# Past loop of a hybrid encoder block: three-product fp16 projection, rows turned by DMA, sums and loads reordered

## The chip, the cores and the metric

One Trainium2 chip, all 8 cores, one launch. Each core owns 512 of the 4,096 frames and runs the same program on its own inputs. The metric is the device time in microseconds of the slowest core.

## What is computed

A pre-normalised block: one combined input projection feeds three head groups, whose gated outputs are concatenated, projected and added to the input, and a last RMSNorm follows.

```python
h = rms_norm(x, g_norm)
gq, gk, gv, gz, g_lr, sq, sk, sv, sz, xq, xz = split(h @ w_in)       # D = 1024 inputs
log_a = log_sigmoid(g_lr @ w_a2 + b_a) / 16                           # decay of the gated linear attention
# A) gated linear attention, chunks of 64 frames, with a state carried over the whole sequence
b = cumsum(log_a, within the chunk); k_dec = k * exp(b_end - b)
state = exp(b_end) * state + k_dec.T @ v                              # scan over all chunks before
o = (q k_dec.T) v + (q * exp(b_end)) @ state_before
# B) sliding-window attention (128 frames, rotary on a quarter, sinks)
# C) cross attention into 256 memory rows: kv = rms_norm(mem, g_mem) @ w_mem_kv
x = x + concat(o_g * silu(gz), o_s * silu(sz), o_x * silu(xz)) @ w_out
return rms_norm(x, g_final)
```

A core doesn't wait for the cores before it: it works out the state that reaches its first frame itself. State before = sum over past frames of k_dec times v, and v is linear in x, so the kernel sums G = x^T k_dec over past tiles (1024 x 256) and multiplies by the value weights once.

## The kernel before

All engine programs are written out by hand, with semaphores; each engine runs its own list in order, and SP issues every DMA. Tiles have 128 rows (`P`), the width of x is 8 blocks of 128 (`KD`). Three stages follow one another.

**Set-up.** SP issues constants, the first past tiles, the weights `w_pk` (272 columns: `gk` and the low-rank columns), `wa2`, positions and the memory tensors (L475 to L489). VectorE (DVE) scales `w_pk` by the norm's gain (L1384) and finds its greatest entry (L1388), turns the memory rows (`memory_turned`, L1255), works out the rotary angles by 28 small steps one behind the other (L1410 to L1435), and the memory keys (L1274). TensorE (PE) projects past tiles 0 and 1, computes memory keys and values (`memory_keys`, `memory_values`) and the halo tile's projection (`halo_project`, `kv_ps<-scratch,x_in`).

**The past loop.** `for i in range(1, NEAR)`, `NEAR = 15`, over tiles of 128 past frames, the nearest first. A tile goes through these steps: SP loads it by rows (`past_load`, into `x_p`) and, from a second input that the host has transposed, turned (`past_load_turned`, into `xT_p`: `hT_hi` or `hT_lo`). ScalarE (ACT) squares the rows (`past_square`, L809), DVE takes the mean (`past_mean`, L1282), GpSimd (POOL) the power -0.5 (`past_pow`, L620). ACT writes the fp16 high half of the scaled rows (`past_high`, L821), DVE the low half (`past_low`, L1290), into `x_split`. PE projects the turned fp32 tile: 8 products with `w_pk` in fp32, in two halves (`past_project`, `past_project_rest`). DVE scales the low-rank columns (`past_low_rank`, L1299), PE turns them (`past_lrT`, L1972), DVE copies them (L1306), PE makes z (`past_z`), ACT its logarithm (`past_log`, L840 to L844), DVE `la` (`past_la`, L1313 to L1320), PE the cumulated sum (`past_cum`), ACT the decay (`past_decay`, L851) and the keys (`past_key`, L832), DVE the decayed keys in fp16 halves (`past_kdec`, L1338 to L1342) and the row that the next tile starts from (`past_nearer`, L1328). PE adds the tile to G in PSUM: 24 fp16 products of 256 columns in four parts (`past_sum`). Iteration i holds the sum of tile i-1, the decay path of tile i and the projection of tile i+1:

```python
past_sum(i - 1, 0); past_lrT(i); past_sum(i - 1, 1); past_z(i)
past_sum(i - 1, 2); past_sum(i - 1, 3)
past_project(i + 1); past_cum(i); past_project_rest(i + 1)
```

Beside it ACT and DVE prepare the seven groups of input weights, three iterations a group: magnitudes of a group (ACT, `magnitudes`, L787), a scale (`group_bound`, `group_scale`, L1180 to L1195), fp16 high halves (ACT `split_high` L800, DVE `split_high` L1203) and low halves (DVE `split_low`, L1213). SP loads each group whole (`raw_load`, L451), 2 MB.

**The core's own four tiles** (from 160 us on): projections with fp16 halves, attention, output. Their code does not change but for the name of a buffer.

## Time and profile before

| | |
|---|---|
| median of 3 runs | 417.84 us (417.81 to 418.12) |
| the profiled execution | 418.09 us |
| its span, slowest core (core 4) | 416.4 us (other cores 412.6 to 414.8) |
| busy in the span | PE 386.2, DVE 268.5, ACT 217.0, POOL 50.1 us |
| granted TensorE clock, core 4 | 0.991 |
| HBM traffic of a core | 48.92 MB read, 2.10 MB written |

The profile is one execution. A row of a timeline gives start, duration, engine, line, operation and the tensors (out<-in), how often it repeats, and in brackets the idle time before it with what ended it. Matmul ends are modelled, so the distance between starts is the surer number. An fp32 product of this kernel shows as two records.

### The profile page before, as it was taken

To read this page: it belongs to the slowest core of one execution; us is meant where nothing else is said; L and a number is where in the kernel's file an instruction comes from. 1 tells how busy PE (TensorE), PEld (TensorE's weight loads), DVE (VectorE), ACT (ScalarE), POOL (GpSimd) and SP (SyncE) were. 2 spreads that over 40 slices of the span, in tenths; PEclk is the share of its full clock that TensorE was granted. 3 is DMA by queue.
4 is the path that set the end of the run, shared out by engine and by line. 5 is a ranking of instruction groups with operands and counts; after the bars stand their busy time and mean duration, and the time that the engine had idled before them with its cause. 6 is when DMAs were issued, how large, how long until landed. Compare 5 with 4: busy or idle time off the path is not lost.

```text
span 416.4 us, 7033 instructions; the slowest of 8 cores (412.6 to 416.4 us)
## 1 busy us (share of the span) xinstructions
PE 386.2 (93%) x2509; PEld 241.9 (58%) x2509; DVE 268.5 (64%) x677; ACT 217.0 (52%) x388; POOL 50.1 (12%) x118
## 2 busy tenths in 40 slices
...
DMA packets 9978, 51.53 MB, mean 124 GB/s; under 512 B 1345, under 2 KB 1362, under 8 KB 7634
## 3 DMA queue, kind: packets, MB, share of 16 engines
q1 hardware_dynamic: 9938, 51.03, 35.8%
...
q14 instruction: 18, 0.15, 0.1%
HBM read 48.92 MB, written 2.10 MB: 123 GB/s over the span
## 4 chain that ended last, share of the span: by engine, by line
PE 75%; DVE 11%; issue 7%; ACT 3%; DMA 2%; POOL 1%; DVEq 0%; SPq 0%; POOLq 0%; ACTq 0%
PE proj L1877 51%; PE score L1877 10%; PE turn L1877 4%; PE decay_ps L1877 3%; PE kv_ps L1877 2%; DMA w_pk<-w_past 2%; DVE W L1213 1%; PE turn L2254 1%; PE score L2099 1%; PE turn L1972 1%; PE turn L1886 1%; ACT decay L851 1%; PE turn L2276 1%; DVE decay L1338 1%; DVE W L1290 1%
## 5 line engine op out<-in xcount | busy, mean ns | idle before, releaser
L1877 PE MATMUL proj<-W,hT_hi 128*128 128x512 f16 (+1 forms) x448 | 125.7, 365 | 0.0
L1877 PE MATMUL proj<-W,hT_lo 128*128 128x512 f16 (+1 forms) x224 | 81.7, 365 | 0.0
L1877 PEld LDWEIGHTS proj<-W,hT_hi 128*128 128x128 f16 x448 | 42.3, 98 | 44.6 <-issue 3.1
L1877 PE MATMUL proj<-w_pk,hT_hi 128*128 128x272 f32 x128 | 34.7, 420 | 10.2 <-DVE w_pk L1384 10.2
L1877 PEld LDWEIGHTS proj<-W,hT_lo 128*128 128x128 f16 x224 | 21.9, 98 | 23.2
L1877 PEld LDWEIGHTS proj<-w_pk,hT_hi 128*128 128x128 f32 x128 | 25.5, 206 | 15.4 <-issue 10.2
L1877 PE MATMUL turn<-w_pk,hT_lo 128*128 128x272 f32 x112 | 28.1, 394 | 0.0
L620 POOL TENSOR_TENSOR small<-small 128x1 f32<-128x1 f32 x15 | 12.7, 848 | 121.7 <-DVE small L1282 121.7
L1877 PE MATMUL proj<-W 128*128 128x512 f16 x120 | 26.6, 379 | 0.0
L1213 DVE SCALAR_TENSOR_TENSOR W<-scratch,small,W 128x512 f16<-128x512 f32 (+1 forms) x40 | 25.8, 685 | 0.0
L1358 DVE SCALAR_TENSOR_TENSOR gates<-tanh_z,proj 128x512 f32<-128x512 f32 (+1 forms) x12 | 7.2, 598 | 25.7 <-ACT tanh_z L878 25.7
L878 ACT ACTIVATE tanh_z<-proj,small 128x512 f32<-128x512 f32 (+1 forms) x12 | 7.4, 616 | 30.9 <-PE proj L1877 30.8
L1877 PE MATMUL score<-gqk,W 128*128 128x256 f16 x168 | 22.5, 273 | 0.9 <-issue 0.7
L1877 PEld LDWEIGHTS turn<-w_pk,hT_lo 128*128 128x128 f32 x112 | 20.5, 191 | 4.0 <-issue 0.3
L809 ACT ACTIVATE tanh_z<-gates 128x1024 f16<-128x1024 f32 x15 | 15.6, 1041 | 10.4 <-DMA gates<-x_past 10.4
L787 ACT ACTIVATE W<-scratch,small 128x1365 f32<-128x1365 f32 (+3 forms) x15 | 19.8, 1318 | 0.5
L1877 PEld LDWEIGHTS proj<-W 128*128 128x128 f16 x120 | 11.5, 98 | 13.8 <-issue 0.6
L1877 PEld LDWEIGHTS score<-gqk,W 128*128 128x128 f16 x168 | 15.2, 98 | 6.8 <-DVE gqk L1342 4.2
L800 ACT ACTIVATE W<-scratch,small 128x512 f16<-128x512 f32 (+1 forms) x25 | 15.5, 670 | 6.4 <-DVE small L1191 6.4
L994 ACT ACTIVATE x_hi<-W 128x512 f16<-128x512 f32 x8 | 5.0, 626 | 25.6 <-DVE W L1624 19.9
L1877 PE MATMUL score<-W 128*128 128x256 f32 x64 | 15.9, 409 | 2.5 <-DVE memT_k L1274 2.5
L1877 PE MATMUL proj<-W,w_pk 128*128 128x512 f32 x40 | 17.9, 597 | 0.0
...
## 6 DMA issues: line engine op xcount, KB each, us to landing
...
gates<-x_past SPq DMA_DIRECT2D x15, 512.0 KB, 5.1
...
hT_hi<-x_past_t SPq DMA_DIRECT2D x8, 512.0 KB, 4.0
...
hT_lo<-x_past_t SPq DMA_DIRECT2D x7, 512.0 KB, 7.1
...
```

Source lines behind the costliest of these rows:

```text
L620: g.tensor_tensor(p_rs[:, i % 2:i % 2 + 1], p_ms[:, i % 2:i % 2 + 1], minus_half[:, 0:1], ALU.pow)\
L787: a.activation(junk, raw_rooms[RAW[g][0]][:, begin:end], ACT.Abs, scale=g_top, accum_out=w_parts[:, g, part:part + 1]).then_inc(s["w_sum_s ...
L800: a.activation(w_hi(g)[:, k, :], raw(g)[:, k, :], ACT.Copy, scale=block_scale(g, k))\
L809: a.activation(square_junk, x_p[i % 2], ACT.Square, accum_out=p_ss[:, i % 2:i % 2 + 1])\
L851: a.activation(decay[:], cum_ps, ACT.Exp).then_inc(q["dec"], 1)
L878: a.activation(tanh_z[:, 0:width], ps[:, cols], ACT.Tanh, scale=unscale_half[:, g:g + 1])\
L994: a.activation(y_junk[:, cols], y[t][:, cols], ACT.Square, scale=D ** -0.5, accum_out=y_ss[:, 2 * t + h:2 * t + h + 1]).then_inc(s["y_ss"], 1)
L1213: v.scalar_tensor_tensor(out=w_lo(g)[:, k, :], in0=raw(g)[:, k, :], scalar=block_scale(g, k), in1=w_hi(g)[:, k, :], op0=ALU.mult, op1=ALU. ...
L1290: v.scalar_tensor_tensor(out=buf[:, 1, :], in0=x_p[i % 2], scalar=p_rs[:, i % 2:i % 2 + 1], in1=buf[:, 0, :], op0=ALU.mult, op1=ALU.subtra ...
L1338: v.tensor_tensor(decay[:], k_p[:, i % 2, :], decay[:], ALU.mult).then_inc(q["kdec"], 1)
L1358: v.scalar_tensor_tensor(out=gates[:, n.p, at:at + width], in0=tanh_z[:, 0:width], scalar=1.0, in1=ps[:, cols], op0=ALU.add, op1=ALU.mult) ...
L1877: return t_.matmul(o, lhsT=l, rhs=r, start=first, stop=last)
```

## The change

The past projection becomes fp16 from tile 2 on (`WHOLE = 2`): `w_pk` is split into fp16 high and low halves in place by DVE (`split_past`, 16 instructions of 272 columns, block 0 into `gv`), and a tile's projection is three products per block (high*high, high*low, low*high), 24 of 272 columns in place of 8 fp32 ones. Its stationary operand is no longer loaded turned from HBM: for tiles 2 to 14 SP issues a DMA transpose from SBUF to SBUF (`past_turn`), from the fp16 halves that `past_high` and `past_low` have written, 128 x 2048 elements into `hT_hi` or `hT_lo`. Those halves now exist three iterations ahead of the sum that reads them, in five rotating buffers. `past_key` is gone from the loop: `past_kdec` reads the projection from PSUM. In iteration i the sum of tile i-1 stays, z and the cumulated sum are those of tile i+1, the projection that of tile i+2, high and low halves of i+3, squares and mean of i+4. Tile 1's decay path and tile 2's projection move ahead of the loop. Groups are loaded in quarters of 512 KB (`raw_quarters`) strewn between the past tiles. The rotary angles go to DVE's start (one multiplication in place of eight, the frequencies by POOL memsets), their sines to ACT's start, and the position load is SP's second. The memory rows' squares come ahead of the first decay on ACT. Low halves of GV's blocks 6 and 7 move into the loop.

```diff
+WHOLE = 2
...
-        split_buf = lambda i: 2 if i == 0 or i >= NEAR else i % 2
+        x_split = [halves_of(W[:, GOFF[GZ]:GOFF[GZ] + D]), halves_of(W[:, GOFF[GZ] + D:GOFF[GZ] + 2 * D]), halves_of(x_in[:, 1, :]),
+                   x_halves, halves_of(W[:, GOFF[GZ] + 3 * D:GOFF[GZ] + 4 * D])]
...
             def past_load_turned(i):
 
+                sp.dma_start(xT_p[i], x_past_t[i]).then_inc(xT_past_in[i], 16)
+
+            def past_turn(i):
+
                 b, q = xT_buf(i), past
-
                 if i > NEAR:
                     sp.wait_ge(q["ps"], i)
                 elif i == NEAR:
                     sp.wait_ge(s["x_hi_s"], 1)
                     sp.wait_ge(s["x_lo_s"], 1)
-                elif i >= 2:
+                else:
                     sp.wait_ge(q["ps"], i - 1)
-                sp.dma_start(xT_p[b], x_past_t[i]).then_inc(xT_past_in[b], 16)
+                sp.wait_ge(q["xhi"], i + 1)
+                sp.wait_ge(q["xlo"], i + 1)
+                sp.dma_start(xT_halves[b].rearrange("p a k r -> p (a k) r"), x_split[split_buf(i)].rearrange("p a d -> p (a d)"),
+                             transpose=True).then_inc(xT_past_in[b], 16)
 
...
+            raw_quarters(SQ, 0, 1)
+            past_load(3)
+            raw_quarters(SQ, 1, 2)
...
+            for i in range(2, NEAR):
+                past_turn(i)
+                if i + 2 < NEAR:
+                    past_load(i + 2)
+                if i == 2:
+                    sp.wait_ge(s["halo"], HALO_PS)
+                    sp.dma_start(x_in[:, 0, :], x[0:P, :]).then_inc(x_in_s[0], 16)
+                    raw_quarters(SQ, 2, 3)
+                if i == 3:
...
+                if i == 4:
+                    raw_quarters(GQK, 0, 2)
+                if i == 5:
+                    raw_quarters(GQK, 2, 3)
+                if i == 6:
+                    raw_quarters(GQK, 3, 4)
                 if i == 7:
...
+                if i == 8:
                     split_through(sp, KVL)
-                    raw_load(XQZ)
+                    raw_quarters(XQZ, 0, 2)
+                if i == 9:
...
-                wait(act, q["G"], i - 1)
-                a.activation(x_split[split_buf(i)][:, 0, :], x_p[i % 2], ACT.Copy, scale=p_rs[:, i % 2:i % 2 + 1])\
+                if i == 4:
+                    act.wait_ge(s["mem_pe"], MEM_VALUES_PS)
+                wait(act, q["G"], i - 1 if i >= NEAR else i - 4)
...
+                past_decay(i)
+                if i + 3 < NEAR:
+                    past_high(i + 3)
+                if i == NEAR - 2:
+                    x_high(Tile(0, 0))
                 if i == NEAR - 1:
...
+            def split_past(k0, k1):
+
+                if k0 == 0:
+                    dve.wait_ge(past["ps"], WHOLE)
+                    step(v.tensor_scalar(past_w_scale, past_rec, W_UP, None, ALU.mult))
+                    step(v.tensor_scalar(past_lr_un, past_pow, 1.0 / W_UP / X_UP, None, ALU.mult))
+                for k in range(k0, k1):
+                    halves = w_pk_halves(k)
+                    v.tensor_scalar(halves[:, 0, :], w_pk[:, k, :], past_w_scale, None, ALU.mult).then_inc(s["wpk_s"], 1)
+                    dve.wait_ge(s["wpk_s"], KD + 2 * k + 1)
+                    v.scalar_tensor_tensor(out=halves[:, 1, :], in0=w_pk[:, k, :], scalar=past_w_scale, in1=halves[:, 0, :],
+                                           op0=ALU.mult, op1=ALU.subtract).then_inc(s["wpk_s"], 1)
...
+                if i < WHOLE:
+                    dve.wait_ge(q["k"], i + 1)
+                    v.tensor_tensor(decay[:], k_p[:, i % 2, :], decay[:], ALU.mult).then_inc(q["kdec"], 1)
+                else:
+                    v.scalar_tensor_tensor(out=decay[:], in0=past_ps(i)[:, 0:GLA_KW], scalar=PAST_K_UP / X_UP / W_UP,
...
+            past_low(0)
             past_mean(1)
-            past_low(0)
-            past_kdec(0)
+            past_low_rank(1)
+            split_past(0, 2)
             past_nearer(0)
             memory_row_means()
+            split_past(2, 4)
+            past_low(1)
+            past_lrT(1)
             memory_row_scales()
+            past_kdec(0)
+            split_past(4, 6)
             memory_keys()
+            past_mean(2)
+            split_past(6, 8)
+            past_la(1)
+            past_low(2)
+            past_mean(3)
+            past_low(3)
+            group_bound(KVL)
+            group_scale(KVL)
+            past_mean(4)
...
+                if not last_near:
+                    past_low_rank(i + 1)
...
+                past_nearer(i)
+                if last_near:
+                    hT_low(Tile(0, 0))
+                past_kdec(i)
+                if i + 3 < NEAR:
+                    past_low(i + 3)
...
+            def past_products(i, blocks):
+
+                if i == WHOLE:
+                    pe.wait_ge(s["wpk_s"], 3 * KD)
+                for k in blocks:
+                    if i < WHOLE:
+                        if i == 0:
+                            pe.wait_ge(s["wpk_s"], k + 1)
+                        ins = mm(past_ps(i), xT_p[i][:, k * P:(k + 1) * P], w_pk[:, k, :], k == 0, k == KD - 1)
+                        continue
+                    x_hi_, x_lo_ = (xT_halves[xT_buf(i)][:, a, k, :] for a in range(2))
+                    w_hi_, w_lo_ = (w_pk_halves(k)[:, a, :] for a in range(2))
+                    mm(past_ps(i), x_hi_, w_hi_, k == 0, False)
+                    mm(past_ps(i), x_hi_, w_lo_, False, False)
+                    ins = mm(past_ps(i), x_lo_, w_hi_, False, k == KD - 1)
...
+                if i in (WHOLE, WHOLE + 1):
+                    pe.wait_ge(q["k"], i - 1)
+                if i > WHOLE + 1:
+                    pe.wait_ge(q["kdec"], 3 * (i - 2) + 1)
...
+            past_lrT(1)
+            halo_project(range(KD // 2))
             memory_row_scales()
+            halo_project(range(KD // 2, KD)).then_inc(s["halo"], 1)
+            past_z(1)
             memory_values()
+            past_project(2)
+            past_cum(1)
...
                 past_sum(i - 1, 0)
-                past_lrT(i)
+                if i + 1 < NEAR:
+                    past_lrT(i + 1)
                 past_sum(i - 1, 1)
-                past_z(i)
-                if i == 1:
-                    group_top(KVL)
+                past_sum(i - 1, 2)
+                if i + 1 < NEAR:
+                    past_z(i + 1)
                 if i == 9:
                     pe.wait_ge(s["tops_s"], 2)
                     to_all(all_ps[V_AT], v_top).then_inc(s["tops_ps"], 1)
                     to_all(all_ps[K_AT], k_top).then_inc(s["tops_ps"], 1)
-                past_sum(i - 1, 2)
                 past_sum(i - 1, 3).then_inc(past["G"], 1)
-                if i == NEAR - 1:
-
-                    pe.wait_ge(past["lrT"], NEAR)
-                    pe.wait_ge(past["k"], NEAR - 1)
-                    x_turn(Tile(0, 0))
-                if i + 1 < NEAR:
-                    past_project(i + 1)
-                past_cum(i)
+                if i + 2 < NEAR:
+                    past_project(i + 2)
                 if i % 3 == 0:
                     group_top(i // 3)
+                if i + 2 < NEAR:
+                    past_project_rest(i + 2)
                 if i + 1 < NEAR:
-                    past_project_rest(i + 1)
-
-
-            pe.wait_ge(past["k"], NEAR)
```

The three places below are those where the engines wait for each other. The first: PE, one iteration of the loop (i = 5). `score`, `decay_ps` and `kv_ps` hold the sum of tile 4; `proj<-wa,lrT` is z, `proj<-la,after` the cumulated sum. Before, with the fp32 projection of tile 6 around the cumulated sum:

```order
L1877 MATMUL score<-gqk,W 128x256 x6
L1972 MATMUL turn<-ident,p_lr 16x128
L1877 MATMUL score<-gqk,W 128x256 x6
L1877 MATMUL proj<-wa,lrT 128x256
L1877 MATMUL decay_ps<-gqk,W 128x256 x6
L1877 MATMUL kv_ps<-gqk,W 128x256 x6
L1877 MATMUL proj<-w_pk,hT_hi 128x272 x4
L1877 MATMUL proj<-la,after 128x256
L1877 MATMUL proj<-w_pk,hT_hi 128x272 x4
```

In the change, the same iteration:

```order
L1963 MATMUL score<-gqk,W 128x256 x6
L2071 MATMUL turn<-ident,p_lr 16x128
L1963 MATMUL score<-gqk,W 128x256 x6
L1963 MATMUL decay_ps<-gqk,W 128x256 x6
L1963 MATMUL proj<-wa,lrT 128x256
L1963 MATMUL kv_ps<-gqk,W 128x256 x6
L1963 MATMUL turn<-gv,hT_lo 128x272 x3
L1963 MATMUL turn<-w_pk,hT_lo 128x272 x21
L1963 MATMUL proj<-la,after 128x256
```

The projection has 24 products of 128 x 272 where it had 8, and the cumulated sum stands behind it and is that of the next tile.

The second: SP, from the last set-up load to the second loop tile (`gates<-x_past` is the row load, `hT_hi`, `hT_lo` are the turned tiles, `w_group` the weights). Before:

```order
L489 DMA W<-w_mem 128x2048
L473 DMA hT_hi<-x_past_t 128x1024
L451 DMA scratch<-w_group 128x4096
L460 DMA gates<-x_past 128x1024
L497 DMA x_in<-x 128x1024
L451 DMA W<-w_group 128x4096
L473 DMA hT_lo<-x_past_t 128x1024
L460 DMA gates<-x_past 128x1024
```

In the change:

```order
L485 DMA gates<-x_past 128x1024
L475 DMA scratch<-w_group 128x1024
L485 DMA gates<-x_past 128x1024
L475 DMA scratch<-w_group 128x1024
L503 DMA_TRANSPOSE hT_hi<-W 128x16x128
L485 DMA gates<-x_past 128x1024
L532 DMA x_in<-x 128x1024
L475 DMA scratch<-w_group 128x1024
L503 DMA_TRANSPOSE hT_lo<-W 128x16x128
L485 DMA gates<-x_past 128x1024
```

Each turned tile is now a transpose that reads `x_split` (here `W`) and stands ahead of the next row load and quarters in SP's list; two row loads and two quarters have moved ahead of the first of them.

The third: DVE at the end of the set-up, from the low half of tile 0 (before) or tile 1 (in the change) to the memory keys (`memT_k<-score`), for which PE's memory values wait. Before:

```order
L1290 SCALAR_TENSOR_TENSOR x_in<-gates,small,x_in 128x1024
L1338 TENSOR_TENSOR decay<-gqk,decay 128x256
L1340 CAST gqk<-decay 128x256
L1342 TENSOR_TENSOR gqk<-decay,gqk 128x256
L1328 SCALAR_TENSOR_TENSOR la_rows<-proj,la_rows 1x256
L1261 TENSOR_SCALAR small<-small 128x1 x2
L1267 COPY memT_k_hi<-small 128x128 x2
L1274 TENSOR_TENSOR memT_k<-score,memT_k_lo 128x256 x2
L1299 TENSOR_SCALAR p_lr<-turn,small 128x16
```

In the change:

```order
L1396 SCALAR_TENSOR_TENSOR w_pk<-w_pk,small 128x272
L1345 SCALAR_TENSOR_TENSOR x_halves<-gates,small,x_halves 128x1024
L1361 COPY lrT<-turn 16x128
L1322 COPY memT_k_hi<-small 128x128 x2
L1408 TENSOR_TENSOR decay<-gqk,decay 128x256
L1413 CAST gqk<-decay 128x256
L1415 TENSOR_TENSOR gqk<-decay,gqk 128x256
L1394 TENSOR_SCALAR w_pk<-w_pk,small 128x272
L1396 SCALAR_TENSOR_TENSOR w_pk<-w_pk,small 128x272
L1394 TENSOR_SCALAR w_pk<-w_pk,small 128x272
L1396 SCALAR_TENSOR_TENSOR w_pk<-w_pk,small 128x272
L1329 TENSOR_TENSOR memT_k<-score,memT_k_lo 128x256 x2
```

The memory rows' scales (`memT_k_hi`) and the keys have the decayed keys of tile 0 (L1408 to L1415) and the splits of `w_pk`'s blocks (L1394, L1396) between and ahead of them; the angles (20 steps) stand at the top of DVE's list.

## Rows read from the trace of the kernel before

**Rows 1.** Windows, core 4: stretch; PE, PEld, DVE, ACT, POOL busy; clock; DMA share, GB/s.
```profile
0.00:48.00 48.00, 33.90 (x134) 26.34 (x135) 20.97 (x75) 17.67 (x31) 8.88 (x30) 0.96 0.94 302
...
76.00:92.00 16.00, 15.95 (x93) 12.07 (x92) 13.34 (x32) 14.08 (x25) 2.65 (x4) 1.00 0.64 200
...
108.00:124.00 16.00, 14.58 (x81) 10.58 (x80) 12.67 (x36) 11.23 (x20) 2.20 (x4) 1.00 0.73 259
...
160.00:200.00 40.00, 39.34 (x254) 23.68 (x255) 31.31 (x77) 24.26 (x38) 2.46 (x7) 1.00 0.19 68
```

**Rows 2.** Timeline of PE, one iteration of the past loop (i = 5).
```profile
79.97 0.83 PE L1877 MATMUL score<-gqk,W 128*128 128x256 f16 x6
...
83.44 2.00 PE L1877 MATMUL proj<-w_pk,hT_hi 128*128 128x272 f32 x8
85.49 0.70 PE L1877 MATMUL proj<-la,after 128*128 128x256 f32 x2
86.03 2.00 PE L1877 MATMUL proj<-w_pk,hT_hi 128*128 128x272 f32 x8
87.91 0.83 PE L1877 MATMUL score<-gqk,W 128*128 128x256 f16 x6
```

**Rows 3.** Timeline of PE: first sum of the loop; first product behind it, and what follows these.
```profile
46.18 0.83 PE L1877 MATMUL score<-gqk,x_in 128*128 128x256 f16 x6 [0.57 <-ACT mem_v L770]
...
160.64 0.39 PE L1877 MATMUL proj<-W,hT_hi 128*128 128x272 f16 x2
...
163.41 0.38 PE L2061 MATMUL turn<-ident,k_twice 128*128 128x128 f32 x2
```

**Rows 4.** Timeline of DVE in the loop, iterations 6 and 7.
```profile
89.10 1.26 DVE L1290 SCALAR_TENSOR_TENSOR W<-gates,small,W 128x1024 f16<-128x1024 f32 x1
90.29 1.40 DVE L1213 SCALAR_TENSOR_TENSOR W<-scratch,small,W 128x512 f16<-128x512 f32 x2
91.61 0.27 DVE L1469 COPY k_twice<-qkv 128x256 f32<-128x256 f32 x1
...
92.17 0.42 DVE L1313 SCALAR_TENSOR_TENSOR la<-proj,la_e 128x256 f32<-128x256 f32 x1
...
93.23 0.14 DVE L1180 TENSOR_REDUCE small<-small 128x1 f32<-128x4 f32 x1
...
94.50 0.43 DVE L1338 TENSOR_TENSOR decay<-gqk,decay 128x256 f32<-128x256 f32 x1 [1.08 <-ACT decay L851]
...
95.97 0.27 DVE L1185 TENSOR_REDUCE small<-turn 128x1 f32<-128x128 f32 x1
...
98.92 1.26 DVE L1203 TENSOR_SCALAR W<-W,small 128x512 f16<-128x512 f32 x3
```

**Rows 5.** Timeline of DVE in the set-up: wait, first and last step of the angles.
```profile
9.71 1.18 DVE L1384 TENSOR_SCALAR w_pk<-w_pk,small 128x272 f32<-128x272 f32 x4 [6.49 <-DMA w_pk<-w_past]
...
23.76 0.15 DVE L1410 CAST rope_t<-rope_t 128x5 f32<-128x5 int32 x1
...
29.74 0.19 DVE L1435 COPY la_hi<-cos_sin 128x40 f32<-128x40 f32 x1
...
50.21 0.90 DVE L1203 TENSOR_SCALAR W<-scratch,small 128x272 f16<-128x272 f32 x3
...
58.59 1.31 DVE L1213 SCALAR_TENSOR_TENSOR W<-scratch,small,W 128x272 f16<-128x272 f32 x3
```

**Rows 6.** Timeline of PE in the set-up: halo projection and memory values.
```profile
30.36 3.83 PE L1877 MATMUL kv_ps<-scratch,x_in 128*128 128x272 f32 x16
...
37.04 8.57 PE L1877 MATMUL score<-W 128*128 128x256 f32 x32 [2.45 <-DVE memT_k L1274]
```

**Rows 7.** DMA of the page: the queue, issues with us to landing; SP's timeline.
```profile
q1 hardware_dynamic: 9938, 51.03, 35.8%
...
gates<-x_past SPq DMA_DIRECT2D x15, 512.0 KB, 5.1
...
88.06 0.33 SPq L473 DMA_DIRECT2D hT_hi<-x_past_t  x1
```

More of the change, by code:

```diff
@@ L177, in build_kernel @@
         cs = sb("cs", [P, 2, ROPE_HALF])
-        small = sb("small", [P, 296])
+        small = sb("small", [P, 316])
         used = [0]
@@ L451, in raw_load, with raw_quarters @@
                 sp.dma_start(raw_rooms[RAW[g][0]][:, 0:KD * GCOLS[g]], w_groups[g]).then_inc(w_raw_in[RAW[g][0]], 16)
+            def raw_quarters(g, begin, end):
+                n = KD * GCOLS[g] // 4
+                for j in range(begin, end):
+                    sp.dma_start(raw_rooms[RAW[g][0]][:, j * n:(j + 1) * n], w_groups[g][:, j * n:(j + 1) * n])\
+                        .then_inc(w_raw_in[RAW[g][0]], 16)
             def past_load(i):
@@ L560, in _ @@
             g = nc.gpsimd
+            for j in range(ROPE_HALF):
+                g.memset(inv_freq[:, j:j + 1], float(rope_inv[j])).then_inc(s["misc_set"], 1)
+            g.memset(x_ms, 0.0).then_inc(s["misc_set"], 1)
             g.memset(ident[:], 0.0).then_inc(s["misc_set"], 1)
@@ L739, in x_high @@
                 act.wait_ge(s["x_ss_s"], t.done())
-                a.activation(x_hi[:], x_in[:, t.p, :], ACT.Copy, scale=x_rs).then_inc(s["x_hi_s"], 1)
+                a.activation(x_hi, x_in[:, t.p, :], ACT.Copy, scale=x_rs).then_inc(s["x_hi_s"], 1)
             def hT_high(t):
@@ L895, in _ @@
             exp_ln_table()
+            past_square(0)
+            past_log(0)
+            past_high(0)
+            past_key(0)
+            past_square(1)
+            memory_rows()
+            past_decay(0)
+            past_high(1)
+            past_key(1)
             memory_row_scales()
-            for part in range(PARTS):
-                magnitudes(KVL, part)
+            past_square(2)
+            past_log(1)
+            past_high(2)
             act.wait_ge(s["halo"], HALO_PS)
@@ L947, in _ @@
                     past_square(i)
-                    past_key(i)
                     past_high(i)
@@ L1434, in _ @@
-            dve.wait_ge(s["set_up_steps"], steps[0])
-            v.tensor_copy(turns_f, ang).then_inc(s["ang_done"], 1)
+                .then_inc(s["ang_done"], 1)
+            for k in range(KD):
+                dve.wait_ge(wpk_in[k * 2 // KD], 16)
+                v.tensor_scalar(w_pk[:, k, :], w_pk[:, k, :], gn[:, k:k + 1], None, ALU.mult).then_inc(s["wpk_s"], 1)
+            dve.wait_ge(s["misc_set"], SET)
+            past_mean(0)
+            dve.wait_ge(s["wpk_s"], KD)
+            v.tensor_reduce(past_top, w_pk_words, AX, ALU.max, apply_absolute_value=True).then_inc(s["past_top_s"], 1)
@@ new lines, in _ @@
+            v.tensor_scalar(past_k_scale, past_rec, PAST_K_UP / X_UP, None, ALU.mult).then_inc(s["past_top_s"], 1)
+            memory_turned(6, KD)
+            past_la(0)
+            dve.wait_ge(xT_past_in[0], 16)
+            v.scalar_tensor_tensor(out=halo_xT.rearrange("p (k r) -> p k r", k=KD), in0=xT_p[0].rearrange("p (k r) -> p k r", k=KD),
+                                   scalar=1.0 / X_UP, in1=gn.unsqueeze(2).to_broadcast([P, KD, P]), op0=ALU.mult, op1=ALU.mult)\
+                .then_inc(s["halo"], 1)
```

323 lines of the change are left out of this document (152 added, 171 removed).

## Prediction

> **What bounds the kernel now.** I read the windows first, then the timelines of PE and DVE in one iteration, then the set-up, last the DMA. The sum is made against the profiled execution, 418.09 us (span 416.4, so 1.7 us lie around it); the median of the runs shown is 417.84, 0.25 less. A change under 0.2% (0.8 us) can't be told from none.
>
> In the loop PE is busy 15.95 of 16 us at a clock of 1.00 (2.4 GHz), DVE 13.3 and ACT 14.1, DMA 0.64 [rows 1]. One iteration, start of a sum to start of the next, is 87.91 - 79.97 = 7.94 us [rows 2], with PE back to back: so PE's own work sets the pace. In it the fp32 projection takes 85.49 - 83.44 and 87.91 - 86.03, together 3.93 us [rows 2]. The loop runs from 46.18 to 160.64, 114.5 us [rows 3]. Its dense work is 13 x 7.94 = 103.2, a last iteration without projection but with the own tile turned (4.0 + 0.9), and five small turns (0.5): 108.6. So 5.9 us are idle.
>
> Before the loop, PE waits 2.45 us for the memory keys [rows 6], which stand on DVE behind 28 steps of angles, 23.76 to 29.93 [rows 5]. After it PE is busy 39.34 of 40 us [rows 1], and no instruction there changes.
>
> **1. PE in the loop.** 24 fp16 products of 128 x 272 are already in this trace: the own tile's first group runs from 160.64 to 163.41, 2.77 us [rows 3]. An iteration becomes 7.94 - 3.93 + 2.77 = 6.78 us. Projections stand in 12 iterations (tiles 3 to 14) where they stood in 13. Dense: 12 x 6.78 = 81.4; i = 13, 4.0 + 0.9; i = 14, only the sum, about 2.7; small turns 0.5: 89.5, against 108.6. That is 19.1 us less.
>
> **2. DVE becomes as long.** From starts to starts [rows 4]: a low half of rows 1.19, `la` with its copies 1.06, decayed keys and nearer row 1.47 (94.50 to 95.97), low-rank scale and copy 0.2 each, a 512-wide low half of weights 0.66, three high halves 1.19 (taken from their 1.26), a group's scale about 1.0. In the new loop: 13 x 2.95 = 38.4; 11 x 1.19 = 13.1; 26 wide low halves 17.2 and 8 narrow ones at 0.44 [rows 5] 3.5; high halves 4 x 1.2 + 0.9 = 5.7; scales 4.0; bounds, key copies and the own tile's halves about 5: 87 us beside PE's 89.5. Two engines in order, 3% apart and each waiting for the other, lose more than the 5.9 us of today, when DVE has slack. I take 0.35 us an iteration on top: 5.9 + 4.6 = 10.5 us idle. Ends: 4 us (the lag gives every hand-over an iteration's room) and 18. Loop: 89.5 + 10.5 = 100.0 in place of 114.5: **-14.5 us**. ACT loses `past_key` and has several squares behind it; from 14.1 of 16 us it falls to some 6.3 an iteration and hides. `past_kdec` now reads PSUM, as `la` already does at 0.42 for the same width [rows 4]: nothing.
>
> **3. Set-up.** The angles move into DVE's wait of 6.49 us for `w_pk` [rows 5]: 20 steps at 0.22 are 4.4 us, over before 9.7. Cover: that wait. What is late instead: `w_pk`'s splits, 8 blocks at 0.30 + 0.44 = 0.74 [rows 5], 5.9 us of DVE, three quarters of them ahead of the memory keys, and the position load that SP issues ahead of `w_pk` (0.3 to 0.4 us [rows 7]). The halo projection starts at 30.36 [rows 6] on a weight load and doesn't move. I put the memory values at 36.4 in place of 37.04 (from 34.6, no wait left, to 40, splits all in the way), and their end at 45.0. Then tile 2's projection (2.8) and the small products follow: loop start 48.4 in place of 46.18, **+2.2 us** (bounds +0.4 to +6). The 0.57 us wait for `mem_v` [rows 3] is covered by them.
>
> **4. DMA.** In the loop's window 259 GB/s take 0.73 of the engines [rows 1], so a full-rate 512 KB (0.524 MB) costs 0.524/355 = 1.5 us. An iteration of 7.7 us needs 1.5 for the row load, some 2.1 for quarters (16 in 11 iterations), and X for the transpose, which the trace does not show. From below: X = 1.5, the same bytes as the load that it replaces (a gain is excluded, the bytes still move). From above: 2,048 pieces of 256 bytes, each priced as a packet: 9,938 packets took 35.8% of 16 engines' 416.4 us, 0.24 us each [rows 7], so 2,048 x 0.24/16 = 31 us. I take the near end, 2 to 3 us, because these are bytes between 128 rows like the load's. It is hidden as long as X < 7.7 - 3.6 = 4.1. Its latency is hidden too: low half of tile j in iteration j - 3, projection in the middle of j - 2, some 7 us later, while loads land in 5.1 [rows 7]. SP issues one DMA in 0.33 us [rows 7], four an iteration, far from full. Behind the transpose SP holds the row load of i + 2; its square is due 7 us later. Cost taken: 0.
>
> The Trainium skill (Advanced Engine Details and Errata, X-Bar Transpose (TRN2)) says that transposing DMAs are as fast as others; no row here shows it. Its page DMA: Bandwidth & Descriptors (Latency and other measured facts) gives 261 GB/s, by which X would be 2.0 us, an estimate, and the sum would stay.
>
> **5. After the loop.** Nothing is added; DVE has two low halves fewer, hidden. The last group's load goes out at the same distance from the loop's end. 0 us.
>
> Sum: 418.09 - 14.5 + 2.2 = 405.8, less 0.25 for the median: about **405.6 us**.
>
> **The rivals.**
> *A, slow transposes (slower).* If X exceeds 4.1 us, the DMA engines set the pace: an iteration is 3.6 + X. The saving is 12.3 us over 12 iterations, 1.0 each, so from X = 5.1 the kernel gets slower. At X = 7: 12 x 10.6 + 8.1 = 135.3, 35 us more than forecast: 441 us. For it: nothing in the trace bounds X near. Against: DMA share 0.64 to 0.73, same bytes. 9%.
> *B, the transpose is issued piece by piece (slower).* If SP must push each piece as an issue of 0.33 us [rows 7], 16 pieces (one per 128 columns) are 5.3 us and still fit, 128 pieces (16 rows each) are 42 us: 12 x 43.6 + 8 = 531, some 837 us in all; it decides from about 22 pieces (8.7 us less four issues). The trace has only one-piece issues. 4%. The Trainium skill (Advanced Engine Details and Errata, DGE: Hardware vs Software) rates the hardware path's transposes as worse; that speaks for A and B, and no row here prices it.
> *C, the hand-overs bind.* DVE's list, not PE's work, sets an iteration of 8.2 us, as today's 1.08 us waits of DVE for the decay hint [rows 4]: 17 us idle in place of 10.5: 412. 20%.
> *D, the lag works.* 4 to 5 us idle, loop start at 47.5: 399. 14%.
> *E, no gain.* C together with a start of the loop 5 us late: 417 to 419. 3%.
>
> **How the numbers follow.** The forecast holds 50%, 402 to 409. Faster: 50 + 20 + 14 = 84%; the same 3%; slower 13% (A and B). The range takes D's 399 and C with a late start up to 418; above it lie A and B, which their prices put far off, and below it little. Predicted 405.6 us, 398.5 to 418.0.
>
> **What would show it.** Loop start near 48.4 and end near 148.5 on PE; 24 products in 2.8 us at a clock of 1.00; an iteration of about 7.6, with DVE busy 90% or more; angles over before 9 us; transposes landing in under 6 us and no wait of PE for `hT_hi` or `hT_lo` in the loop; memory values from about 36.4. Wrong if PE waits for a turned tile, if ACT waits for rows (`gates`), or if an iteration differs from 7.6 by more than 0.5.

## The result and the profile after

| | before | changed |
|---|---|---|
| ratio of the runs | 1 | 0.9906, 95% interval [0.9876, 0.9935] |
| the profiled execution | 418.09 us | 415.35 us (span 413.6) |
| first sum of the loop on PE, mean of the 8 cores (slowest) | 44.1 (46.2) | 49.1 (50.9) |
| first product of the own tiles, mean (slowest) | 158.5 (160.6) | 154.9 (157.8) |
| loop between the two, mean | 114.5 | 105.8 us |

The kernel is about 1% faster, 417.84 x 0.0094 = 3.9 us, where the forecast was 12.2. Left out of each ratio are executions in which a die ran at a lower clock or that took over 1.5% more than the kernel's fastest, 13 of the changed kernel's 20 and 2 of 20 before (the median of the changed kernel's 20 is 419.44 us; with the three of the 13 that show no low clock, 416.2 to 418.4, the gain would be 0.7%), while e5 below keeps one execution, e7, e8 and e9 two each, all read by their traces, and the trace of e12 is of one left out. The stretch behind the loop didn't change: the slowest core enters it 2.8 us earlier, and the profiled execution is 2.7 us shorter.

Windows of the changed kernel, core 7, the slowest (columns as in [rows 1]):

```profile
0.00:48.00 48.00, 33.15 (x139) 25.85 (x140) 31.18 (x93) 21.85 (x40) 8.60 (x41) 1.00 0.81 240
48.00:100.00 52.00, 45.13 (x354) 34.55 (x352) 39.30 (x116) 38.96 (x70) 9.26 (x13) 1.00 1.00 236
100.00:140.00 40.00, 33.15 (x244) 24.84 (x245) 32.39 (x80) 27.58 (x49) 3.96 (x4) 0.96 0.98 223
```

The engine that was to set the pace, PE, is busy 78.3 of 92 us; the 16 DMA engines, which were at 0.64 to 0.73 [rows 1], are at 1.00 and 0.98, though they move 236 and 223 GB/s, less than the 259 that took 0.73 before [rows 1]. What PE does is what was forecast. Its timeline: the first product on a turned tile, ahead of the loop, and one iteration that nothing holds up:

```profile
46.03 0.52 PE L1963 MATMUL proj<-gv,hT_hi 128*128 128x272 f16 x3 [1.77 <-DMA hT_hi<-W]
...
84.12 0.82 PE L1963 MATMUL score<-gqk,W 128*128 128x256 f16 x6
...
87.58 0.51 PE L1963 MATMUL turn<-gv,hT_lo 128*128 128x272 f16 x3
87.93 2.60 PE L1963 MATMUL turn<-w_pk,hT_lo 128*128 128x272 f16 x21
90.36 0.59 PE L1963 MATMUL proj<-la,after 128*128 128x256 f32 x2
90.79 0.82 PE L1963 MATMUL score<-gqk,x_in 128*128 128x256 f16 x6
```

From sum to sum 6.67 us [rows 2: 7.94], the 24 fp16 products 2.78. But not every iteration is like this one. ACT's waits in the loop (engine, line, what it waited for: us in all, times, longest), then its timeline at three long iterations:

```profile
ACT tanh_z L857 <- DMA gates<-x_past: 13.7, 6, 4.5
ACT decay L900 <- PE proj L1963: 7.3, 7, 2.2
ACT W L835 <- DMA scratch<-w_group: 6.4, 3, 4.0
```

```profile
50.31 1.06 ACT L857 ACTIVATE tanh_z<-gates 128x1024 f16<-128x1024 f32 x1 [4.48 <-DMA gates<-x_past]
...
58.38 1.06 ACT L857 ACTIVATE tanh_z<-gates 128x1024 f16<-128x1024 f32 x1 [2.88 <-DMA gates<-x_past]
...
104.16 1.06 ACT L857 ACTIVATE tanh_z<-gates 128x1024 f16<-128x1024 f32 x1 [2.26 <-DMA gates<-x_past]
105.12 0.18 ACT L857 ACTIVATION_READ_ACCUMULATOR tanh_z<-gates 128x1 f32 x1
107.19 1.43 ACT L835 ACTIVATE W<-scratch,small 128x1365 f32<-128x1365 f32 x1 [1.88 <-DMA scratch<-w_group]
```

ACT waits for rows and for weight quarters, and each engine runs its list in order, so PE pays for it two hand-overs later. Around the third of these waits, DVE and PE:

```profile
105.34 0.15 DVE L1337 TENSOR_SCALAR small<-small 128x1 f32<-128x1 f32 x1 [1.31 <-ACT tanh_z L857]
...
106.36 0.28 PE L2071 MATMUL turn<-ident,p_lr 128*16 128x128 f32 x1 [0.92 <-DVE p_lr L1355]
...
109.08 0.41 DVE L1383 SCALAR_TENSOR_TENSOR la_rows<-proj,la_rows 1x256 f32<-1x256 f32 x1 [1.93 <-issue]
...
109.64 0.67 PE L1963 MATMUL proj<-wa,lrT 17*128 17x256 f32 x2 [1.70 <-DVE la_rows L1383]
```

The late row's square (L857) holds DVE's mean (L1337), behind which the low-rank scale stands that PE's turn needs; the late quarter holds ACT's magnitudes (L835), behind which the decay stands (ACT, at 108.62) that `la_rows` and then z need. PE waits for a turned tile 1.77 us ahead of the loop and 1.7 us in it; the transposes themselves are in time, what they push aside is not. DMA of the page, and SP's timeline (issue time of the queue's instruction):

```profile
q1 hardware_dynamic: 37266, 51.03, 44.0%
```

```profile
45.51 7.15 SPq L503 DMA_TRANSPOSE hT_lo<-W  x1
52.76 0.51 SPq L485 DMA_DIRECT2D gates<-x_past  x1
53.32 0.42 SPq L475 DMA_DIRECT2D scratch<-w_group  x1
55.22 4.51 SPq L503 DMA_TRANSPOSE hT_hi<-W  x1
```

The same 51.03 MB are now 37,266 packets [rows 7: 9,938]: 27,328 more for 13 transposes, some 2,100 each, pieces of 256 bytes. SP is held 1.9 to 7.2 us by each transpose and 0.4 to 0.9 by the loads behind it (the forecast had 0.33), and the row load and the quarters stand behind it. Two causes fit this: **theory 1**, a transpose keeps all 16 engines busy for long; **theory 2**, it holds SP, and the engines have room. Rival C is **theory 3**: the hand-overs bind, and the DMA waits are beside the point.

### The profile page after: what moved, and what is told of

Read it like the earlier page. It is cut to its first block, busy times and chain, and to the rows that moved or that the text cites. A ratio compares the mean times of both kernels' runs of the same rounds, so it can differ in the third digit from the quotient of the medians.

```text
span 413.6 us, 7222 instructions; the slowest of 8 cores (406.3 to 413.6 us)
## 1 busy us (share of the span) xinstructions
PE 372.8 (90%) x2613; PEld 234.0 (57%) x2613; DVE 273.5 (66%) x687; ACT 210.3 (51%) x375; POOL 47.4 (11%) x114
## 3 DMA queue, kind: packets, MB, share of 16 engines
q1 hardware_dynamic: 37266, 51.03, 44.0%
## 4 chain that ended last, share of the span: by engine, by line
PE 64%; issue 15%; DVE 6%; DMA 4%; ACT 1%; POOL 1%; SPq 1%; DVEq 0%; POOLq 0%; ACTq 0%
PE proj L1963 46%; PE score L1963 6%; DMA scratch<-w_group 4%; PE decay_ps L1963 3%; PE turn L1963 2%; PE kv_ps L1963 2%; PE turn L1972 1%; PE score L2205 1%; PE turn L2360 1%; DVE W L1268 1%; POOL small L673 1%; PE turn L2382 1%; DVE w_pk L1396 1%; DVE W L1725 0%; PE turn L2271 0%
## 5 line engine op out<-in xcount | busy, mean ns | idle before, releaser
L1963 PE MATMUL proj<-w_pk,hT_hi 128*128 128x272 f16 (+1 forms) x163 | 25.2, 311 | 10.4 <-DVE w_pk L1481 10.4
L1963 PEld LDWEIGHTS proj<-w_pk,hT_hi 128*128 128x128 f16 (+1 forms) x163 | 19.2, 119 | 14.4 <-issue 10.3
L857 ACT ACTIVATE tanh_z<-gates 128x1024 f16<-128x1024 f32 x15 | 15.8, 1051 | 16.6 <-DMA gates<-x_past 16.6
L835 ACT ACTIVATE W<-scratch,small 128x1365 f32<-128x1365 f32 (+5 forms) x15 | 19.8, 1321 | 6.7 <-DMA scratch<-w_group 6.4
L1963 PE MATMUL turn<-w_pk,hT_lo 128*128 128x272 f16 (+1 forms) x142 | 20.8, 301 | 0.0
L1963 PEld LDWEIGHTS proj<-W 128*128 128x128 f16 x120 | 11.5, 98 | 13.8 <-issue 0.6
L1049 ACT ACTIVATE x_halves<-W 128x512 f16<-128x512 f32 x8 | 5.0, 627 | 25.6 <-DVE W L1710 19.9
L1963 PEld LDWEIGHTS turn<-w_pk,hT_lo 128*128 128x128 f16 (+1 forms) x142 | 15.7, 111 | 3.7 <-issue 0.3
L1963 PE MATMUL score<-W 128*128 128x256 f32 x64 | 14.4, 381 | 0.8 <-DVE memT_k L1329 0.8
L1963 PE MATMUL score<-gqk,W 128*128 128x256 f16 x108 | 14.2, 273 | 0.9 <-issue 0.9
L1963 PE MATMUL proj<-wa,lrT 17*128 17x256 f32 x30 | 10.3, 423 | 5.0 <-DVE la_rows L1383 5.0
## 6 DMA issues: line engine op xcount, KB each, us to landing
W<-w_mem SPq DMA_DIRECT2D x2, 1024.0 KB, 20.5
```

The costliest lines, as they stand in the source:

```text
L835: a.activation(junk, raw_rooms[RAW[g][0]][:, begin:end], ACT.Abs, scale=g_top, accum_out=w_parts[:, g, part:part + 1]).then_inc(s["w_sum_s ...
L857: a.activation(square_junk, x_p[i % 2], ACT.Square, accum_out=p_ss[:, col]).then_inc(q["ss"], 1)
L1049: a.activation(y_junk[:, cols], y[t][:, cols], ACT.Square, scale=D ** -0.5, accum_out=y_ss[:, 2 * t + h:2 * t + h + 1]).then_inc(s["y_ss"], 1)
L1963: return t_.matmul(o, lhsT=l, rhs=r, start=first, stop=last)
```

## The experiments

One table for all of them, worked out from ACT's timelines: the time from one `decay` to the next (its 15 `Exp`, numbered by tile), mean of the 8 cores. Start and end are those of decay 1 and decay 14. The second row of the changed kernel is another execution of the same code up to the last output (that of e6): its loop differs by 2.8 us, so a difference of that size in one trace proves nothing by itself.

| kernel | start | 1-2 | 2-7 | 7-8 | 8-10 | 10-11 | 11-14 | 1-14 | end |
|---|---|---|---|---|---|---|---|---|---|
| before | 52.4 | 7.6 | 40.5 | 7.9 | 17.4 | 7.9 | 24.7 | 106.1 | 158.6 |
| changed | 50.2 | 10.7 | 35.6 | 10.1 | 14.5 | 9.2 | 20.1 | 100.2 | 150.4 |
| changed, second execution | 49.9 | 10.4 | 33.9 | 9.8 | 14.3 | 9.2 | 19.9 | 97.4 | 147.4 |
| e1 plain copy | 47.2 | 8.6 | 32.9 | 7.6 | 14.4 | 7.2 | 20.1 | 91.0 | 138.2 |
| e2 rows first | 50.7 | 9.3 | 38.2 | 11.3 | 14.3 | 9.7 | 19.8 | 102.6 | 153.3 |
| e5 rows by ACT | 49.3 | 10.7 | 36.2 | 11.1 | 14.9 | 9.2 | 19.9 | 101.9 | 151.2 |
| e4 GZ later | 49.4 | 10.1 | 34.7 | 10.0 | 14.5 | 10.1 | 20.5 | 100.0 | 149.4 |
| e8 spread | 49.8 | 10.3 | 35.0 | 8.8 | 14.3 | 9.8 | 21.0 | 99.2 | 149.0 |
| e11 copies 8, 9, 11, 12 | 49.5 | 10.1 | 34.6 | 7.3 | 14.7 | 7.0 | 20.7 | 94.4 | 143.8 |
| e12 copies 5, 6, 7, 10 | 49.5 | 9.8 | 33.4 | 11.5 | 14.9 | 9.4 | 20.2 | 99.2 | 148.7 |
| e10 early quarters | 50.1 | 8.0 | 33.9 | 7.8 | 14.4 | 7.1 | 20.5 | 91.7 | 141.8 |
| e13 with GZ back | 50.5 | 8.2 | 34.9 | 9.1 | 14.3 | 7.9 | 20.0 | 94.5 | 145.0 |
| e7 halves by POOL | 49.2 | 13.0 | 39.5 | 9.1 | 17.2 | 9.8 | 20.7 | 109.3 | 158.5 |

**e1: a plain copy in place of each transpose.**

```diff
-sp.dma_start(xT_halves[b]..."p (a k) r", x_split[...]..., transpose=True)
+sp.dma_start(xT_halves[b]..."p (a k r)", x_split[...]...)
```

> Each of the 13 transposes becomes a plain copy of the same 512 KB between the same two buffers (so the turned tiles hold rows that are not turned, and the output is not the reference's). Theory 1, transposes keep all 16 DMA engines busy for about 4.0 us each, so that the loop's loads come late: a copy costs like a row load, 1.5 us, the loop's DMA share falls from 0.94-0.99 to about 0.65, the waits of ACT for rows and quarters (13.7 + 6.4 us in the changed kernel) go, and the time falls to 402 to 407 us. Theory 2, SP is held by each transpose (1.9 to 7.2 us in the changed kernel) and what stands behind it in SP's list comes late: a plain copy is issued in a few tenths of a us, so the time falls too; the two theories differ in the DMA share before the waits, and by the next runs. Theory 3, the hand-overs between DVE and PE bind and the DMAs do not: still 412 to 416 us.

403.85 us, ratio 0.9683 [0.9642, 0.9724]: 13.2 us faster than before, all that the forecast had promised. Theory 3 falls. Core 4, the slowest, from 48 to 140 us, and the queue of the page:

```profile
48.00:140.00 92.00, 84.69 (x663) 65.97 (x663) 81.25 (x223) 76.79 (x136) 14.88 (x18) 1.00 0.72 250
```

```profile
q1 hardware_dynamic: 12098, 51.03, 37.2%
```

The share falls from 0.99 to 0.72. Queue time 0.440 x 413.6 = 182.0 us against 0.372 x 402.3 = 149.7: 32.3 us for 13 transposes, 2.5 each above a copy. These are the slowest cores of the two traces; on the mean of the eight it is 178.3 against 149.7, 2.2 each.

**e2: rows first. e5: rows on ACT's queue.** Two ways to free the row load from the transpose ahead of it in SP's list.

```diff
# e2
-past_turn(i); past_load(i + 2)
+past_load(i + 2); past_turn(i)
# e5: SP loads rows to tile 5 only; at the end of ACT's iteration i
+act.wait_ge(past["ss"], i + 4); act.wait_ge(past["xlo"], i + 4)
+a.dma_start(x_p[(i + 5) % 2], x_past[i + 5])...
```

> The row load of tile i+2 stands ahead of the transpose of tile i in SP's list. Theory 1 (engines full): the same bytes and the same transposes, so within 2 us of the changed kernel (413 to 417); the wait only moves from the rows to the quarters or to the turned tiles. Theory 2 (SP held): rows land before ACT asks, ACT's wait for them falls from 13.7 us to under 4, time 408 to 411. Theory 3: no change.

> The row loads of tiles 6 to 14 are issued by ACT on its own queue at the end of its iteration, so no transpose stands ahead of them; the transposes and quarters stay with SP. Theory 1 (engines full): rows then share the engines with a transpose in flight and take longer to land (over 5 us from issue), the DMA share stays at 0.95 or more, 412 to 417 us. Theory 2 (SP held): ACT's wait for rows falls under 4 us, 407 to 411 us. Theory 3: no change.

e2: ratio 1.0045 [1.0022, 1.0067], 0.4% slower than before. ACT's wait for rows is gone, as theory 2 said, but the loop takes 102.6 us, as now the quarters and the turned tiles are late (waits of ACT and PE in the loop of core 5, the slowest):

```profile
ACT decay L900 <- PE proj L1963: 17.5, 10, 4.9
ACT W L835 <- DMA scratch<-w_group: 9.6, 3, 6.4
PE proj L1963 <- DMA hT_hi<-W: 5.6, 3, 4.0
```

e5: the ratio on record, 1.0172 [1.0112, 1.0232], agrees with its other three executions (422.7 to 425.7 us), not with the profiled one, 416.31 us, on whose trace I rest; none is faster than the changed kernel's. With nothing ahead of them in their queue the rows still come late: they land 5.9 us after their issue in the median, 10.3 at the longest, and the engines are at 0.95 from 48 to 100 us and 0.89 from 100 to 140 (core 2):

```profile
48.00:100.00 52.00, 44.31 (x348) 33.97 (x347) 39.38 (x115) 38.38 (x69) 9.26 (x13) 1.00 0.95 229
```

```profile
ACT tanh_z L857 <- DMA gates<-x_past: 13.4, 5, 4.0
```

13.4 us where it was 13.7. Theory 2 falls: without SP's hold the rows are as late, as the engines are full, and whatever goes first, something else waits.

**e6: prices by themselves.** Behind the last output 5 transposes, 5 copies and 5 loads of 512 KB, each kind one alone and then four together.

> The changed kernel with 15 DMAs of 512 KB behind its last output, when nothing else runs, each batch waited for before the next: 1 transpose alone, 4 transposes together, 1 copy between buffers alone, 4 copies, 1 load from memory alone, 4 loads (outputs and time up to there as before). Theory 1 (a transpose keeps all 16 engines busy for 4.0 us): the batch of 4 transposes takes 16 us of busy engines at 131 GB/s and about 18 us in all, the 4 copies and the 4 loads 6 us busy, about 8 us in all each. Theory 2 (only SP is held, the engines are as fast as for a copy): the 4 transposes have the engines busy for about 6 us, and SP is held for 2 to 7 us by each.

SP's timeline and the windows between the first issues of each kind (core 4; PE has no work, its clock is at 0.50):

```profile
410.74 13.46 SPq L608 DMA_TRANSPOSE scratch<-W  x5
426.83 6.19 SPq L611 DMA_DIRECT2D scratch<-W  x5
436.60 5.86 SPq L613 DMA_DIRECT2D scratch<-x_past_t  x5
```

```profile
410.74:426.83 16.09, 0.00 (x0) 0.00 (x0) 0.00 (x0) 0.00 (x0) 0.00 (x0) 0.50 0.87 163
426.83:436.60 9.77, 0.00 (x0) 0.00 (x0) 0.00 (x0) 0.00 (x0) 0.00 (x0) 0.50 0.67 268
436.60:450.50 13.90, 0.00 (x0) 0.00 (x0) 0.00 (x0) 0.00 (x0) 0.00 (x0) 0.50 0.56 189
```

All engines: 16.09 x 0.87 / 5 = **2.80 us for a transpose**, 9.77 x 0.67 / 5 = 1.31 for a copy, 13.90 x 0.56 / 5 = 1.56 for a load (1.4 to 1.6 by core). SP is held about as long as the engines need, 13.46 / 5 = 2.7 us by a transpose, and 1.2 by a copy too. My 4.0 was too high for a transpose alone; in the loop it is 1.31 + 2.2 = 3.5 on the mean of the cores, 3.8 on the slowest, an estimate with the copy at its price alone. The trace's packets tell its parts: the 2,048 packets of 256 bytes of a transpose take 3.2 us of all engines in the loop (mean of the cores) and 2.8 here, and the 4,096-byte packets of the other transfers 213 ns each where they take 195 in e1. So a transpose takes longer among loads, and they beside it; why stays open. The Trainium skill (Advanced Engine Details and Errata, X-Bar Transpose (TRN2)) has transposes as fast as other DMAs; these rows show twice the time of a copy, 2.80 us against 1.31.

**e4, e8: fewer and better spread quarters.** e4 puts the quarters of GZ behind tile 14 and its magnitudes behind the loop; e8 moves one quarter of XQZ and one of GV a tile earlier besides.

```diff
# e4
-if i == 7: raw_quarters(GZ, 0, 1)    # 10: (1, 2); 13, 14: one each
+if i == 14: raw_quarters(GZ, 0, 4)
# e8: XQZ at 7, 8, 9, 9; GV at 10, 11, 12, 12
```

> The quarters of GZ that were issued at tiles 7, 10 and 13 (and 14) all stand behind tile 14, and the first magnitudes of GZ behind the loop, so the loop has three to four quarters, about 6 to 8 us of all 16 engines, less. Theory 1: the loop ends 5 to 7 us earlier, and part of it is paid back behind the loop where GZ is then waited for; 410 to 414 us. Theory 2: the quarters stand behind transposes in SP's list and few wait for them, so the rows come as late as before; within 1.5 us of the changed kernel. Theory 3: no change, or slower by the magnitudes moved behind the loop (0.9 us).

> The run with GZ behind tile 14, and besides the quarters of XQZ at tiles 7, 8, 9, 9 (not 8, 8, 9, 9) and those of GV at 10, 11, 12, 12 (not 11, 11, 12, 12). Theory 1, refined: an iteration is long where its transpose (4.0), row load (1.5) and quarters (1.5 each) sum to more than the 6.8 us of PE: with two quarters 8.5, two such in a row make the iteration of 10 us. Spread, only tiles 4, 9 and 12 have two: the 13 iterations take 94 to 98 us in place of 100, time 408 to 412. Theory 2 (SP held): the order of transposes and rows is the same, no change beyond 1 us against the run with GZ later.

e4: ratio 0.9916 [0.9875, 0.9956] where the changed kernel had 0.9906, the loop 100.0 us: 4.5 us of engine time less in it (three quarters), and nothing gained that shows. So the sum over the loop is not what binds here; I had expected 5 to 7 us. e8: loop 99.2 us, its two executions 416.27 and 419.17; step 7-8 falls by 1.2 us, the others stay, one core (107 us) is slow. A miss too; a likely reason, which e10 tries, is that the last two quarters of a group still stood together behind the transpose that precedes their use.

**e11, e12: the same saving at different tiles.** Copies for four tiles each (the table names them): those with two quarters beside them, or with one.

```diff
+if i in (8, 9, 11, 12):    # e12: (5, 6, 7, 10)
+    sp.dma_start(..., rows)...   # not turned
```

> The changed kernel with plain copies in place of transposes for tiles 8, 9, 11 and 12 alone, where two quarters are issued with each (those turned tiles then hold rows that are not turned, and the output is not the reference's). A copy takes 2.5 to 2.7 us less of all engines. If bursts bind (the long iterations of 10 and 9 us around tiles 8 and 11): nearly all of the 10 us saved counts, the 13 iterations take 92 to 94 us, time 406 to 409 us. If the sum over the loop binds throughout: the same as the next run.

> As the run before, but plain copies for tiles 5, 6, 7 and 10 alone, where one quarter is issued with each (output again not the reference's). If bursts bind: the iterations around tiles 8 and 11 stay at 8 to 10 us, the 13 iterations take 97 to 99 us, time 411 to 414 us. If the sum over the loop binds throughout: a gain like that of the run before.

e11: ratio 0.9808 [0.9773, 0.9843], loop 94.4. e12: 0.9906 [0.9874, 0.9937], loop 99.2. The same engine time taken away is worth 5.8 us at the one place and 1.0 at the other; against the changed kernel's second execution it would be 3.0 and nothing. Cores 0 and 1 of e12's trace took 109.1 and 104.8 us; the other six took 96.7 on the mean, with steps 7-8 and 10-11 at 10.8 and 8.7. The times don't overlap either: 408.1 to 411.1 us in e11, 411.5 to 413.6 in e12. In e11 steps 7-8 and 10-11 are 7.3 and 7.0; in e12 they stay long. So the place counts, though e11 gave less than the nearly 10 us that I had expected. The bursts bind: transpose, row load and two quarters are 3.5 + 1.6 + 3.1 = 8.2 us against PE's 6.7, twice in a row, and the magnitudes wait for a whole group.

**e10: quarters where the engines are idle.** In e8 SP waits from 33 to 41 us for the first transpose's rows, and the engines idle, at 0.33 and 0.59 (core 0):

```profile
36.00:40.00 4.00, 3.55 (x16) 3.15 (x17) 3.72 (x11) 3.73 (x8) 0.59 (x1) 1.00 0.33 133
40.00:44.00 4.00, 3.62 (x17) 2.85 (x15) 1.90 (x3) 3.21 (x6) 0.55 (x1) 1.00 0.59 110
```

```diff
+raw_quarters(SQ, 1, 4); raw_quarters(GQK, 0, 1)     # ahead of the first transpose
+# GQK one a tile at 3, 4, 5; the own tile's rows at 6, not 2; XQZ 1, 2, 1 at 7, 8, 9; GV 1, 2, 1 at 10, 11, 12; GZ at 14 as in e4
```

> The spread run, and besides the last two quarters of SQ and the first of GQK stand ahead of the first transpose (the engines are at 0.33 and 0.59 of their time from 36 to 44 us in the spread run), GQK follows one quarter a tile, the load of the first own tile's rows moves from tile 2 to tile 6, and of XQZ and GV two quarters come one tile before the last, not with it. Theory 1: some 3 quarters and a row load (about 6 us of all engines) leave the stretch from 44 to 70 us, so the slow step from tile 1 to tile 2 (10 us) becomes 7 to 8 and the 13 iterations take 93 to 96 us against 98 to 100 in the spread run: 405 to 410 us. If the loop keeps its 98 to 100 us, the bytes in the loop are not what binds.

408.97 us, ratio 0.9812 [0.9781, 0.9843]: faster than both kernels, by 1.9% and 0.9%. Core 4, the fastest, from 48 to 140 us:

```profile
48.00:140.00 92.00, 88.26 (x704) 69.12 (x702) 84.19 (x232) 76.23 (x136) 13.58 (x18) 1.00 0.93 239
```

All 13 transposes run, the engines are at 0.93 on this core and at 0.86 to 0.90 on the others, and the loop takes 91.7 us, as with copies (91.0). What is left against e1 is the start, 3 us: PE waits for the first turned tile, with a consequence on cores 1, 3 and 7. Core 3:

```profile
47.52 0.86 PE L1958 MATMUL proj<-gv,hT_hi 128*128 128x272 f16 x3 [3.33 <-DMA hT_hi<-W]
```

```profile
44.00:48.00 4.00, 0.67 (x4) 0.33 (x4) 0.61 (x2) 1.72 (x4) 0.00 (x0) 0.84 0.96 195
48.00:52.00 4.00, 4.00 (x18) 2.76 (x17) 0.44 (x2) 1.53 (x3) 0.00 (x0) 0.50 1.17 218
```

Behind this wait the granted clock is 0.50 (1.2 GHz), and the first sum starts at 53.8 where core 4's starts at 49.0. The same holds on core 1 (wait of 4.4 us) and core 7 (4.0), but core 5 waited 3.5 us and kept 1.00; what decides isn't settled.

**e13: GZ back in the loop of e10.**

> The early-quarters kernel with the four quarters of GZ back at tiles 7, 10, 13 and 14 and the first magnitudes of GZ back in the loop: 3 quarters, 4.5 us of all engines, more in the loop, two of them right beside the quarters of XQZ and GV. If only the place of the other bytes mattered, the 13 iterations stay at 91 to 93 us and the time at 407 to 410 us. If the loop has no room left once the quarters are well placed (the early-quarters kernel has its engines at 0.87 from 48 to 140 us), the steps from tile 7 to 8 and from 10 to 11 grow by 1 to 2 us each again: 94 to 96 us, 411 to 414 us.

411.53 us, ratio 0.9849 [0.9822, 0.9876], loop 94.5: steps 7-8 and 10-11 grow by 1.3 and 0.8 us. With e4 alone GZ's absence was worth nothing, here 2.8 us, no more than two executions of the changed kernel differ by; that the sum counts once the places are right rests on those two steps, which the expectation had named. So of e10's gain in the loop over the changed kernel, 8.5 us, 5.7 are there with GZ in the loop as before (5.7 and 2.9 against the second execution).

**e7, e9: turned rows from memory, halves by POOL.** Tiles 4 to 12 come turned from memory, POOL cuts the halves; e9 with e8's places.

```diff
+g.tensor_copy(flat[:, 0, :], xT_stage[i % 2])                                   # high
+g.tensor_tensor(flat[:, 1, :], xT_stage[i % 2], flat[:, 0, :], ALU.subtract)    # low
```

> Tiles 4 to 12 come as in the kernel before from memory in turned fp32 rows (1.5 us of the engines), and POOL cuts them into the two fp16 halves (2 instructions of 128x1024 a tile; the row scale then goes into the products with the decay and the low-rank columns); tiles 2, 3, 13 and 14 are still turned by DMA. The fp16 products, the lag and the quarters stay. Theory 1: 9 transposes at 4.0 us become 9 loads at 1.5, so the loop's engines are asked for about 22 us less, its DMA share falls under 0.85, ACT hardly waits for rows, and the 13 iterations take 91 to 94 us in place of 97 to 103: 403 to 408 us, if POOL needs under 6 us a tile. Theory 3 (hand-overs bind): no faster than the changed kernel, as POOL adds one more hand-over: 414 to 420 us.

> Halves by POOL for tiles 4 to 12 and the spread quarters together. Theory 1: DMA demand per iteration 1.5 + 1.5 + 1.5 to 3.0 = 4.5 to 6.0 us, under the 6.8 of PE, so spreading adds little to the run with POOL alone: 402 to 407 us, loop of 13 iterations 90.5 to 93 us. Theory 3: no gain over the changed kernel.

Ratios on record 1.0271 [1.0186, 1.0356] and 1.0282 [1.0219, 1.0345]; the two executions kept of each give less, 422.1 and 426.6, 423.4 and 427.9 us, 1.0 to 2.4% over the kernel before. Loops 109.3 and 109.8: a miss of mine, though the DMA share did fall, to 0.73 (48 to 100 us) and 0.61 (100 to 140, e7, core 1). POOL needs only 1.04 us for the high half and 2.1 to 2.5 for the low. But DVE slows down. Its groups from 66 to 140 us, first e1 (core 4), then e7 (core 1; count, busy us, mean ns), then two of the nine in e7 with POOL's low half beside the first:

```profile
L1415 DVE TENSOR_TENSOR gqk<-decay,gqk 128x256 f16<-128x256 f32 x11 | 4.7, 426 | 0.4
L1368 DVE SCALAR_TENSOR_TENSOR la<-proj,la_e 128x256 f32<-128x256 f32 x11 | 4.6, 421 | 1.7 <-ACT la_e L893 1.5
```

```profile
L1452 DVE TENSOR_TENSOR gqk<-decay,gqk 128x256 f16<-128x256 f32 x9 | 11.3, 1255 | 0.3
...
L1404 DVE SCALAR_TENSOR_TENSOR la<-proj,la_e 128x256 f32<-128x256 f32 x9 | 3.8, 417 | 0.0
```

```profile
88.47 2.12 POOL L733 TENSOR_TENSOR hT_lo<-W,hT_lo 128x1024 f16<-128x1024 f32 x1
88.56 2.31 DVE L1452 TENSOR_TENSOR gqk<-decay,gqk 128x256 f16<-128x256 f32 x1
...
107.83 0.43 DVE L1452 TENSOR_TENSOR gqk<-decay,gqk 128x256 f16<-128x256 f32 x1
```

The subtraction with two inputs in SBUF takes 1255 ns in place of 426, the one of the same width that reads one input from PSUM 417 as before. The mean hides two sizes: four of the nine take 2.2 to 2.3 us, each beside a low half of POOL, and end 0.3 us behind it, five take 0.43 as in e1. DVE is busy 38.7 of 40 us (100 to 140 us, core 1) and sets the iteration. The Trainium skill (GPSIMD Engine Reference, Specifications) says that the two engines contend where DVE has two SBUF inputs; the trace agrees.

## Why the prediction was wrong, step by step

1. *PE in the loop, 6.78 us an iteration:* right. 6.67, and 2.78 for the 24 products.
2. *DVE as long as PE, 10.5 us idle:* too high by some 4 us. Where turning is cheap (e1) PE's loop takes 95.9 us on the mean of the cores against 100.0 forecast, so 6.4 idle; that one core, the slowest, took 99.9 doesn't bear the term out, as the other seven took 94.7 to 96.4. So the lag works much as rival D had it, and the hand-overs cost little; rival C is out.
3. *Set-up, +2.2 us:* the angles are over by 8.6 us and hidden, as forecast. The shift itself I took from the slowest core, which was 2 us behind the others before. On the mean it is 2.9 in e1, and 5.0 in the changed kernel: 2.1 of it are the transposes (e1 has all else alike), which I had at nothing. Mis-sized.
4. *DMA, cost 0:* **the step that failed**, in three parts. The price: 2 to 3 us was right for a transpose alone (2.80), but in the loop it is 3.5, on the slowest core 3.8. The condition: X < 4.1 was drawn from the mean iteration, with 2.1 us of quarters; two quarters are 3.1 us, and the quarters come in pairs. X of 3.5 is under the mean bound and over that of a pair (7.7 - 1.5 - 3.1 = 3.1). The queue: "SP issues one DMA in 0.33 us" fails for transposes (1.9 to 7.2 us), though e5 shows that this hold isn't what makes the rows late. Together: the loop 105.8 - 95.9 = 9.9 us, the start 2.1, 12.0 of the 15.6 us that the mean core gains in e1.
5. *After the loop, 0:* right. On the mean of the cores 255.5 us lie between the first product of the own tiles and the end of the span, before and after.

Of the rivals, A named the mechanism, but had it set in for every iteration from X = 4.1 on, and only from 5.1 on as a loss. What happened is A in four steps of 13 (1-2, 7-8, 10-11 and a part of 2-7: 2.1 + 2.5 + 2.0 + 2.7 us over e1; the last is only 1.0 in the second execution). B is out: SP is held no longer than the engines need, 2.7 us where nothing else runs (e6), and taking the rows out of its list helps nothing (e5). The signs that I had set up told it: ACT waits for rows, iterations differ from 7.6 us by more than 0.5, and the median landing of a group of transposes is up to 7.7 us, not under 6.
